# RWKV triangular inverse: last doubling level computed on its 64x64 non-zero blocks

## The diff under test

At the last level (v = 5) the blocks to merge are two of 64, so the masked matrix has one non-zero block, rows 0 to 63 and columns 64 to 127. The change multiplies only that block: `P1` becomes a 64x64 product from `w_AT` directly, ScalarE copies it to partitions 64 to 127, and `XTU` becomes a 64x64 product of the lower right block of `w_XT` and `P1`. Its result is the block of `w_XT` that was zero, so VectorE copies it where it added a 128x512 tile before. GpSimd's mask of this level goes away. The transposition `XTC` of the inverse stays as it is.

```diff
-           AT=16, XTi=4, Xi=4, LTm=24, P1=24, Xu=20, XTc=20, XTu=4, w_tok=2, u_tok=2, S_zero=1, Sbd=2,
+           AT=16, XTi=4, Xi=4, LTm=20, P1=24, Xu=20, XTc=20, XTu=4, w_tok=2, u_tok=2, S_zero=1, Sbd=2,
@@ TensorE
-                        need(pe, "LTm", l, 12 * tt + 2 * v + g + 1)
+                        if v < LEVELS - 1:
+                            need(pe, "LTm", l, 10 * tt + 2 * v + g + 1)
...
                         for i in range(4):
-                            m = mm(b[:, i * P:(i + 1) * P], w_LT[:, 4 * g + i, :], w_X[:, 4 * g + i, :],
-                                   start=True, stop=True)
+                            if v < LEVELS - 1:
+                                m = mm(b[:, i * P:(i + 1) * P], w_LT[:, 4 * g + i, :], w_X[:, 4 * g + i, :],
+                                       start=True, stop=True)
+                            else:
+                                m = mm(b[0:64, i * 64:(i + 1) * 64], w_AT[0:64, 4 * g + i, 0, 64:P],
+                                       w_X[0:64, 4 * g + i, 0:64], start=True, stop=True)
...
                         for i in range(4):
-                            xt, p1 = w_XT[:, 4 * g + i, :], w_P1[:, 4 * g + i, :]
-                            lhs, rhs = (xt, p1) if v < LEVELS - 1 else (p1, xt)
-                            m = mm(b[:, i * P:(i + 1) * P], lhs, rhs, start=True, stop=True)
+                            if v < LEVELS - 1:
+                                m = mm(b[:, i * P:(i + 1) * P], w_XT[:, 4 * g + i, :], w_P1[:, 4 * g + i, :],
+                                       start=True, stop=True)
+                            else:
+                                m = mm(b[0:64, i * 64:(i + 1) * 64], w_P1[64:P, 4 * g + i, 0:64],
+                                       w_XT[64:P, 4 * g + i, 64:P], start=True, stop=True)
@@ ScalarE
-                            up(copy(w_P1[:, 4 * g:4 * g + 4, :], b[:, :].rearrange("p (h n) -> p h n", h=4)), "P1")
+                            if v < LEVELS - 1:
+                                up(copy(w_P1[:, 4 * g:4 * g + 4, :], b[:, :].rearrange("p (h n) -> p h n", h=4)), "P1")
+                            else:
+                                up(copy(w_P1[64:P, 4 * g:4 * g + 4, 0:64],
+                                        b[0:64, 0:256].rearrange("p (h n) -> p h n", h=4)), "P1")
@@ VectorE
-                        up(TTo(w_XT[:, hs, :], w_XT[:, hs, :], b[:, :].rearrange("p (h n) -> p h n", h=4), ALU.add), "XTu")
+                        up(V.tensor_copy(w_XT[0:64, hs, 64:P], b[0:64, 0:256].rearrange("p (h n) -> p h n", h=4)), "XTu")
@@ GpSimd
-                    for v in range(LEVELS):
+                    for v in range(LEVELS - 1):
```

## What the kernel has to compute

```python
def step(state, inp):
    r_t, w_t, k_t, v_t, a_t, b_t = inp
    sa = jnp.einsum('bhij,bhj->bhi', state, a_t)
    state = (state * w_t[:, :, None, :] + sa[..., None] * b_t[:, :, None, :]
             + v_t[..., None] * k_t[:, :, None, :])
    return state, jnp.einsum('bhij,bhj->bhi', state, r_t)
```

## Baseline

| | |
|---|---|
| median of 3 executions | 2162.37 us (2159.34 to 2166.39) |
| profiled execution | 2158.88 us, span 2157.0 us |
| granted TensorE clock | 0.961 |
| TensorE busy (matmul) | 2013.6 us, 93% |
| VectorE busy | 1621.3 us, 75% |
| ScalarE busy | 1252.1 us, 58% |
| GpSimd busy | 145.1 us, 7% |
| share of the chain of waits | PE 77%, DVE 12%, issue 5%, ACT 4%, POOL 1% |

### One profiled run, no edit

How to read it: one execution, slowest core, us unless ns; L and a number is a source line. 1 busy time by engine, 2 the same in 40 slices (tenths; PEclk the granted TensorE clock), 3 DMA queues, 4 the chain that set the end, 5 groups by cost and what they waited for, 6 DMA issues and landing times.

```text
span 2157.0 us, 29620 instructions
## 1 busy us (share of the span) xinstructions
PE 2013.6 (93%) x10924; PEld 1734.2 (80%) x10924; DVE 1621.3 (75%) x1865; ACT 1252.1 (58%) x1482; POOL 145.1 (7%) x131
## 2 busy tenths in 40 slices
PE   7988999889999988899879999999999999999996
PEld 7877888789989777888768878788887888888785
DVE  6758465655548748464649999899999999899996
ACT  5434335344435434334337778787777878787784
POOL 0211330000000201330000000000000000000000
PEclk9999999999998999899979999999999999999999
DMA  7333115444452333014519999899998999999993
GB/s 264 115 117 117 40 40 195 156 142 173 154 203 89 127 118 117 1 40 150 194 38 350 361 338 373 311 376 348 349 358 320 378 328 372 351 333 372 330 373 118
DMA packets 212833, 486.89 MB, mean 226 GB/s; under 512 B 10528, under 2 KB 14752, under 8 KB 212544
## 3 DMA queue, kind: packets, MB, share of 16 engines
q1 hardware_dynamic: 207936, 481.37, 61.6%
q10 hardware_dynamic: 4736, 3.40, 0.6%
HBM read 483.69 MB, written 1.05 MB: 225 GB/s over the span
## 4 chain that ended last, share of the span: by engine, by line
PE 77%; DVE 12%; issue 5%; ACT 4%; POOL 1%; DMA 1%; DVEq 0%; SPq 0%; ACTq 0%; POOLq 0%
PE bank L1250 8%; PE bank L1252 8%; PE bank L1251 8%; PE bank L1243 4%; PE bank L1245 4%; PE bank L1244 4%; PE bank L948 2%; PE bank L1134 2%; PE bank L1136 2%; PE bank L1137 2%; PE bank L970 2%; DVE slab_r L2035 2%; PE bank L610 2%; PE bank L597 2%; PE bank L611 2%
## 5 line engine op out<-in xcount | busy, mean ns | idle before, releaser
L2338 DVE TENSOR_TENSOR split<-slab,split 128x1024 fp32r<-128x1024 f32 x672 | 799.5, 1220 | 47.9 <-ACT split L1725 28.1
L1725 ACT CAST split<-slab 128x1024 fp32r<-128x1024 f32 x672 | 697.0, 1050 | 153.5 <-PE bank L1252 94.3
L1250 PE MATMUL bank<-split 128*128 128x512 f32 x896 | 356.8, 398 | 12.6 <-DVE split L2338 12.6
L1252 PE MATMUL bank<-split 128*128 128x512 f32 x896 | 350.8, 392 | 0.0
L1251 PE MATMUL bank<-split 128*128 128x512 f32 x896 | 349.6, 390 | 0.0
L2056 DVE TENSOR_TENSOR split<-slab,split 128x1024 fp32r<-128x1024 f32 x122 | 148.5, 1224 | 146.6 <-ACT split L1606 145.9
L1606 ACT CAST split<-slab 128x1024 fp32r<-128x1024 f32 x122 | 126.9, 1048 | 169.8 <-PE bank L1137 62.8
L1428 ACT CAST slab_r<-slab 128x1024 fp32r<-128x1024 f32 x116 | 120.6, 1049 | 160.2 <-PE bank L599 117.6
L1250 PEld LDWEIGHTS bank<-split 128*128 128x128 f32 x896 | 168.7, 188 | 50.6 <-DVE split L2338 17.1
L1252 PEld LDWEIGHTS bank<-split 128*128 128x128 f32 x896 | 168.5, 188 | 36.8
L1251 PEld LDWEIGHTS bank<-split 128*128 128x128 f32 x896 | 169.0, 189 | 33.2
(11 more groups left out here) (357 smaller groups left out, 3619.7 us busy)
## 6 DMA issues: line engine op xcount, KB each, us to landing
slab<-in_moe_wg SPq DMA_DIRECT2D x112, 1024.0 KB, 7.1
slab<-in_moe_wu SPq DMA_DIRECT2D x112, 1024.0 KB, 7.3
slab<-in_moe_wd SPq DMA_DIRECT2D x112, 1024.0 KB, 7.0
slab<-in_w_in SPq DMA_DIRECT2D x32, 2048.0 KB, 7.8
slab<-in_w_branch SPq DMA_DIRECT2D x6, 2048.0 KB, 7.9
slab<-in_ffn_wg SPq DMA_DIRECT2D x5, 2048.0 KB, 7.8
slab<-in_ffn_wu SPq DMA_DIRECT2D x5, 2048.0 KB, 7.7
slab<-in_ffn_wd SPq DMA_DIRECT2D x5, 2048.0 KB, 7.8
```

The source lines that it names most:

```text
L1250: mm(out[:, :], e_xh[:, par, kt, :], hi[:, ws], start=kt == 0, stop=False)
L1252: m = mm(out[:, :], e_xh[:, par, kt, :], lo[:, ws], start=False, stop=kt == KT - 1)
L1725: up(copy(ring(i)[0], e_raw[h % RAW][:, (i % 2) * QUARTER:(i % 2 + 1) * QUARTER]), "m_hi")
L2338: up(TTo(lo, e_raw[h % RAW][:, (i % 2) * QUARTER:(i % 2 + 1) * QUARTER], plain(hi), ALU.subtract), "m_lo")
```

## Measured

New time over old: 0.9959, so close to no change.

| | before | changed |
|---|---|---|
| median | 2162.37 us (2159.34 to 2166.39) | 2154.78 us (2149.35 to 2156.64) |
| executions | 7 | 7 |
| ratio | | 0.9959, 95% interval 0.9944 to 0.9973 |
| profiled execution | 2158.88 us, span 2157.0, clock 0.961 | 2154.95 us, span 2153.1, clock 0.960 |

The account below looks back on a forecast made before the run. TensorE was taken to bound the kernel: narrower P1 and XTU save 1.85 us per level, a wait for ScalarE leaves 1.35, four times 5.4 us, nearly all reaching the end. Forecast 2157 us, range 2150 to 2164.

Parts of the forecast that it names:

- TensorE bounds the level, and the mask is worth nothing: Last level: waits run on TensorE alone, about 4.6 us; removed mask, smaller copy and smaller add save nothing by themselves.
- The pace of the narrow instructions: P1 and XTU, last level: 64 weight columns save 0.05 us per instruction, about half the 0.11 us pace.
- The gain per level: Last level: P1 and XTU save 1.85 us, some returns as a wait, leaving 1.35 us per level.
- The wait for ScalarE: Last level: ScalarE's second transposition copy ends about 0.5 us after the shortened XTU of the first group.
- Everything behind the level moves with it: Behind the last level: work waits for the same chain, so nearly all of 5.4 us should reach the end.
- The total: Whole kernel: 2157 us, range 2150 to 2164, gain 0.25%; chances faster 0.34, within 0.3% 0.59, slower 0.07.
- Its rival: Last level: short instructions keep the old pace; exposed copies and new reads cost 0.5 us a level, giving 2164 us.

## Review

### Why the prediction was right, and which of its steps missed

**The main cause.** TensorE's products of the last level are narrower, and each of the four levels, with the product behind it, is 0.67 us shorter (6.35 to 5.69 us, rounded pieces of the chain), 2.7 us of path. With the products and ScalarE's copy of the first one put back to full width, and GpSimd's mask still gone, the kernel took 2160.28 us beside 2159.55 us before, ratio 1.0004 (0.9991 to 1.0016); with the narrow products and GpSimd's mask put back it took 2155.39 us, ratio 0.9972 (0.9959 to 0.9984). The timed gain therefore follows the width of TensorE's products. The path explains 2.7 us of it; what the timed runs show beyond that stays open, as the last paragraph of this section says.

**TensorE bounds the level, and the mask is worth nothing: right.** The prediction read the chain of waits, found no piece on GpSimd, ScalarE or VectorE in the level, and gave the mask, the smaller copy and the smaller add no value. The two runs above show it for the mask: 10.2 us less busy GpSimd, and a gain of more than 1.9 us from it lies outside the interval. The smaller copy and the smaller add were not tried by themselves.

**The pace of the narrow instructions: right.** The prediction took 0.8 ns a column from a 32-column weight load and estimated that 64 columns halve the pace of 0.111 us an instruction. Inside a narrow group the trace has 0.058 us from start to start, and the 64-column load itself takes 135 ns where the 128-column one took 192, 0.057 us less. "TensorE: Matmul & The Clock Gate" of the Trainium skill, section "LDWEIGHTS (loading the stationary operand)", says that the load's time goes with the columns and not with the rows. The trace agrees: with all 128 rows and 64 columns the pace was again 0.058 us and a group 0.61 us.

**The gain per level: twice too large, 1.35 us predicted and 0.67 measured.** The missing term is the cost of changing the shape of the weights. From start to start, the first two instructions of a narrow group take 0.205 and 0.107 us instead of 0.058 each, about 0.20 more; the first two wide ones behind it take 0.149 and 0.166 instead of 0.110, about 0.10 more. The prediction had no term for this. A level has three such groups (the first product, P1, twice, and the last, XTU), because a wide transposition stands behind each P1 group: 3 times 0.30, 0.9 us. It is what lengthened the untouched transpositions from 0.44 to 0.59 us, and most of what lengthened the product behind from 1.73 to 1.93. The sum now closes: the 32 instructions of a level save 1.70 us, shape changes take 0.9, the wait takes 0.3, and the kernel before had a hitch of its own of 0.12 us between two instructions of the last product (XTU), which comes back now: 1.70 + 0.12 - 0.9 - 0.3 leaves 0.6 us against 0.67 measured. "TensorEngine Tiling (Array Packing)" of the Trainium skill, section "Key Properties", says that changing the tiling mode drains TensorE. The trace agrees in direction, with the 0.30 us a group above; the run with 128 rows and 64 columns adds that narrow columns alone bring the cost.

**The wait for ScalarE: right in kind, 0.5 us predicted, 0.3 measured.** The second copy of a transposition ends 0.06 us before the second XTU group starts; from start to start TensorE stood 0.30 us longer there than inside a group.

**Everything behind the level moves with it: right as far as the path goes.** Each level's 0.67 us is still there at the next level, apart from steps that the granted clock makes. Layer 0 shows this best: against the kernel before, TensorE is 0.88 us early ahead of the first level, 1.55 us early behind it, the same 1.55 us at the next level and 2.22 us behind that.

**The total: 2157 us predicted, range 2150 to 2164, measured 2154.78.** The range held, in part by luck. The sum behind it was 5.4 us of path where the traces show 2.7, and the timed gap was 7.6 us in the first comparison and 4.2 and 3.9 us in the medians of two later kernels with narrow products. The forecast was counted down from 2162.37 us, the median of 3 executions; 35 later executions of the same kernel have a median of 2159.55 us. So the forecast started 2.8 us too high and took 2.7 us too much off, and the two errors offset each other; the 2.2 us by which the measured median lies lower still belong to what the timed runs gained beyond the path, which no term foresaw. The prediction had a gain of 0.25% and gave 0.59 to staying within 0.3%; the ratio came to 0.41%. Its rival, that narrow instructions keep the old pace, did not happen.

**What the path leaves over.** Here are 31 executions with narrow products (7 of the changed kernel, 12 with the mask kept, 12 with 128 rows) and 47 with wide ones (35 of the kernel before, 12 with the products back at full width), grouped by their time, with the mean granted clock of each group. Another 17 of the kernel before, run later beside the filled kernels, have a mean of 2159.8 us and would change little:

```
                     executions   mean us   mean clock
wide,   2158 to 2162     28        2159.5     0.9603
narrow, 2154 to 2158     23        2156.0     0.9603
wide,   over 2162        11        2164.1     0.9593
wide,   under 2158        8        2157.2     0.9619
narrow, 2152 to 2154      1        2153.3     0.9640
narrow, under 2152        7        2150.3     0.9627
```

The commonest groups have the same clock and are 3.5 us apart, near the 2.7 us of the path. The means are 5.6 us apart (2160.2 and 2154.6), since the narrow kernels have a group of executions at a higher clock and the wide ones a group at a lower. These groups were cut by time, though; sorted by clock instead, wide and narrow products are 4.2 us apart at 0.960 (22 and 11 executions) and 3.4 us at 0.961 (16 and 9). In the profiled executions before and after, the clock costs the changed kernel 6.3 us behind the second block of layer 0 and gives back 4.8 us in layer 1, where a fall of 10.2 us is missing; smaller steps give 1.6 us, and 0.9 us was there ahead of the change. Filling TensorE's two waits for ScalarE in the second block took away both of these large falls, yet the filled kernels, 2155.29 and 2150.12 us, stayed 5.2 us apart, and at the one clock that both have three times, 0.963, they are 5.4 us apart. So two things stay open: why kernels with narrow products more often run with less time at 1.2 GHz, and the 0.7 us or more by which they are faster than the path says at the same listed clock. The listed clock is rounded to 0.001, a step that goes with about 2 us, so it can't settle the second.

### What to carry to other kernels

Cutting a product to its non-zero block paid here because the columns of the weights shrank to 64. Cutting the rows from 128 to 64 as well gave nothing, and 64 columns of moving data on weights that stay 128 wide kept the old pace of 0.11 us. Count a change of shape at 0.3 us for the way in and out, as measured in this trace: of the 0.4 us that a group of 8 narrow instructions saved, 0.3 went to the wide transpositions around it. Putting the narrow products next to each other should save part of that; it was not tried. Before asking what a 0.67 us piece is worth, look at how far the same kernel's executions lie apart by their granted clock, and at waits on the path of a busy TensorE that another product could fill.

### What the runs showed of the hardware that was not expected

- A change of the weights' column width between TensorE instructions, here from 128 to 64 and back, cost 0.20 us going narrow and 0.10 us going wide again; with 64 columns, 64 or 128 rows made no difference (group of 8: 0.60 and 0.61 us).
- Each layer's second block has two waits of 0.68 us within 3 us on an otherwise busy TensorE. In all six profiled executions in which they were not filled, one layer had a long fall to 1.2 GHz there and the other had none (granted clock 0.80 or 0.81 against 1.00 where the changed kernel and the one before are set side by side). The fall was in layer 0 in the three kernels with both products narrow, and in layer 1 in the two with wide products and in the one with only XTU narrow. Why it changes layers stays open: an earlier start of the work ahead does not sort them, as the kernel with the mask kept ran 0.22 us later ahead of the level than the one at full width and has its fall in layer 0 all the same.
- Two added products of 0.70 us in each layer's second block made the kernel before 0.23% faster (ratio 0.9977, 0.9969 to 0.9986), and its clock stayed at 1.00 in both windows.
